# Decoder layer on one core: query and key tiles transposed by VectorE in 32x32 blocks, with the block rows moved through DRAM

## The chip, the cores and the metric

The kernel runs on one core of a Trainium2 chip. The metric is device time of one execution in microseconds (us); lower is better.

## What is computed

One decoder layer over 256 tokens of width 2048, in float32. One wide projection gives queries and keys of two attention branches (8 heads of 128 each, so four column groups of 1024), values, gates and a small indexer.

```python
h = rms_norm(x, norm_gain)
proj = einsum('bsd,dn->bsn', h, w_in)
qa, ka, va, ga, qi, ki, wi, qb, kb, vb, gb, ma, mb = split(proj)
qa, ka = (apply_rope(rms_norm(t, gain), cos, sin) for t, gain in ((qa, a_q_gain), (ka, a_k_gain)))
qb, kb = (apply_rope(rms_norm(t, gain), cos, sin) for t, gain in ((qb, b_q_gain), (kb, b_k_gain)))
# A: keys chosen by the indexer's top 64, softmax, values;  B: difference of two softmaxes
x = x + (sigmoid(ma) * (oa * silu(ga) @ w_o_a) + sigmoid(mb) * (ob * silu(gb) @ w_o_b)) @ w_out
```

The attention products contract over the 128 numbers of a head, so roped queries and keys, which come out of the projection with tokens on partitions, must be transposed to have the head's numbers on partitions.

## The kernel before

The input projection runs in column chunks of 512 (`CW`), each in 8 units; a unit is two 128-row slices of the weights. Every weight tile is split into a high and a low part in order to keep float32 accuracy: SyncE loads `raw` (512 KB a unit, four slots), ScalarE writes `hi` (`make_hi`, line 819), VectorE writes `lo` (`make_lo`, line 1068), and TensorE runs twelve matmuls of 512 columns a unit (lines 527 to 529), three for each of two slices and two row tiles. `make_hi` for unit u+4 is issued in place of unit u, and waits until TensorE has finished unit u, whose slot it takes; `make_lo` follows it on VectorE; TensorE needs it at the start of unit u+4. The orders on all engines are written out by hand, with counters (semaphores) between them.

Chunks 0 to 2 are the indexer's, chunks 3 to 10 (`C_QK` up to `C_V`) are the queries and keys of A and B, two chunks for each of the four groups. While TensorE works on chunk c, the other engines finish chunk c-1:

- ScalarE, place i = 0: `qk_chunk` drains PSUM into `stage` (line 832), then takes eight sums of squares, writing junk to `swapped` (line 856).
- GpSimd: `root` makes the reciprocal roots `r_h` (lines 453, 455).
- VectorE, i = 1, 2, 3: `norm_rope` scales `stage` (line 1101), makes the cosine and sine products into `roped` and `swapped` (lines 1084, 1088) and adds them (line 1092, `rope_done`).
- TensorE, i = 6: `transpose_roped` waits for `rope_done`, and transposes eight 128x128 blocks of `roped` into two PSUM banks (line 569).
- ScalarE, i = 7: `qkT_out` copies them from PSUM to their homes; VectorE, i = 7: `qk_lo_out` writes the low parts (line 1151).

The work on chunk 10 falls into chunk 11, the first of the value chunks. The value buffer `v` is filled from chunk 12 on; its last half of row tile 0 (columns 1024 to 2047) only from chunk 14 on. From chunk 12 on, ScalarE and VectorE also work on the indexer's scores, for which TensorE does a few small products. GpSimd's only work from chunk 4 to chunk 11 is `root`, once a chunk; it issues no transfers.

Of the kernel before, what the change touches and what calls it, by code (L numbers as in the profile page):

```python
# [26 lines left out]
F32 = mybir.dt.float32  # L27
# [17 lines left out]

CW = 512
X_CUTS = (0, 1, 2, 4, 6, 8, 10, 12, 14, 16)
X_FRONT = KT + HD // 2
# [85 lines left out]
def build_layer(nc, x, x_columns, positions, w_in, a_q_gain, a_k_gain, b_q_gain, b_k_gain,  # L134
# [4 lines left out]
    with ExitStack() as ctx:  # L139
# [49 lines left out]

        K_LO, Q_LO, K_FIRST = slice(0, S), slice(S, S + P), slice(S + P, CW)  # L190

        def of_map(t, part, home):
# [26 lines left out]
        swapped = sb("swapped", [P, RT, CW])  # L219
        swapped_r = sb("swapped_r", [P, RT, CW], F32R, at=swapped_at)  # L220

        QB_COLS = 3 * P
# [86 lines left out]

        h_squares, r_h_ready, rope_done = sem("h_squares"), sem("r_h_ready"), sem("rope_done")  # L310
        qk_transposed, qkT_ready, qk_lo_ready = sem("qk_transposed"), sem("qkT_ready"), sem("qk_lo_ready")

# [112 lines left out]
        def _(pool):  # L425
# [89 lines left out]
        def _(pe):  # L515
# [43 lines left out]

            def transpose_roped(n, blocks=4):  # L560

                pe.wait_ge(rope_done, n + 1)
                if not isinstance(n, int) or n > 0:
# [6 lines left out]
                if isinstance(n, int) and n == C_QK - 1:  # L570
# [25 lines left out]
            for c in range(2, C_QK + 2):  # L596
                for i in range(CK):
                    if (c, i) == (2, 0):
                        pe.wait_ge(ident_ready, 1)
                        transpose_roped(0, IDX_BLOCKS[0])  # L600
                    if c >= 2 and i == 6:
                        transpose_roped(c - 1, IDX_BLOCKS[c - 1] if c <= C_QK else 4)
                    w_in_unit(c, i, chunk_bank(c), chunk_width(c))
            with pe.Fori(0, 3) as pair:
                for turn in range(2):
                    c = pair * 2 + (C_QK + 2 + turn)
                    for i in range(CK):
                        if i == 6:
                            transpose_roped(c - 1)
                        w_in_unit(c, i, chunk_bank(C_QK + 2 + turn))  # L610

            def index_scores(c):

                eight = INDEX_CHUNKS.index(c)
                if eight == 0:
                    pe.wait_ge(qkT_ready, C_V)
                    pe.wait_ge(qk_lo_ready, C_V)
                else:
                    pe.wait_ge(idx_relu, 8)
# [50 lines left out]
            for c in range(C_V, C_O):  # L670
                for i in range(CK):
                    u = c * CK + i
                    if c == C_V and i == 6:
                        transpose_roped(C_V - 1)
                    if c in INDEX_CHUNKS and i == 1:
# [3 lines left out]
                    if U_A <= u < U_B:  # L679
                        h, step = divmod(u - U_A, 4)  # L680
                        if step == 0:
                            if h < 2:
                                pe.wait_ge(idx_relu, IDX_HEADS)
                                pe.wait_ge(qkT_ready, C_V)
                            else:
# [103 lines left out]
        def _(act):  # L789
# [69 lines left out]

            def qkT_out(n):  # L860

                act.wait_ge(qk_transposed, n + 1)
                four = ps[:, T0:T0 + 2, :].rearrange("p a (b s) -> p a b s", b=2)
                if (n - C_QK) // 2 % 2 == 0:
                    activation(of_blocks(n, slice(P, S), qk_hi), four[:, :, :, P:S], ACT.Copy)
                    activation(of_blocks(n, slice(0, P), qkT), four[:, :, :, 0:P], ACT.Copy).then_inc(qkT_ready, 1)
                else:
                    activation(of_blocks(n, slice(0, S), qk_hi), four, ACT.Copy)
                    activation(of_four(n, K_FIRST, m), four[:, :, :, 0:P], ACT.Copy).then_inc(qkT_ready, 1)

# [31 lines left out]
            for c in range(1, C_QK + 2):  # L902
                for i in range(CK):
# [16 lines left out]
                    if (c, i) == (2, 1):  # L920
                        index_T_out(0)
                    if c >= 2 and i == 7:
                        (index_T_out if c <= C_QK else qkT_out)(c - 1)
# [22 lines left out]
            for c in range(C_V, C_O):  # L946
                for i in range(CK):
                    u = c * CK + i
                    if i == 0:
# [8 lines left out]
                        else:  # L958
# [4 lines left out]
                                     ACT.Sigmoid if c == C_O - 1 else ACT.Copy)  # L963
                    if c == C_V and i == 7:
                        qkT_out(c - 1)
                    h = index_head(c, i)
                    if h is not None:
# [3 lines left out]
                        else:  # L971
                            act.wait_ge(rope_done, C_V)
                        for (bank, at), to in zip(index_homes(INDEX_CHUNKS[h // 8], h), (slice(0, P), slice(P, QB_COLS))):
# [65 lines left out]
        def _(dve):  # L1039
# [35 lines left out]
            def rope_products(n, width, cos_of, sin_of, rows, cols=CW):  # L1075
# [3 lines left out]
                                         for t in (stage, roped, swapped))  # L1079
                if 0 in rows and not (isinstance(n, int) and n == 0):  # L1080
                    dve.wait_ge(qk_transposed, n)
                for r in rows:
                    c_tab = cos_of(r).unsqueeze(1).to_broadcast([P, heads, width])
# [48 lines left out]
            def index_lo_out(n):  # L1132
# [8 lines left out]
                ins.then_inc(qk_lo_ready, 1)  # L1141

            def qk_lo_out(n):

                dve.wait_ge(qkT_ready, n + 1)
                four = ps[:, T0:T0 + 2, :].rearrange("p a (b s) -> p a b s", b=2)
                if (n - C_QK) // 2 % 2 == 0:
                    cols, to = slice(P, S), of_four(n, Q_LO, m_r)
                else:
                    cols, to = slice(0, S), of_four(n, K_LO, m_r)  # L1150
                tt(to, four[:, :, :, cols], of_blocks(n, cols, qk_hi).bitcast(F32),
                   ALU.subtract).then_inc(qk_lo_ready, 1)

# [16 lines left out]
            for c in range(1, C_QK + 2):  # L1170
                for i in range(CK):
# [10 lines left out]
                    if c == C_QK + 1 and 1 <= i <= 3:  # L1182
                        norm_rope(c - 1, 0, i - 1)
                    if (c, i) == (2, 1):
                        index_lo_out(0)
                    if c >= 2 and i == 7:
                        (index_lo_out if c <= C_QK else qk_lo_out)(c - 1)
# [31 lines left out]
            for c in range(C_V, C_O):  # L1219
                for i in range(CK):  # L1220
                    u = c * CK + i
                    if c == C_V and 1 <= i <= 3:
                        norm_rope(c - 1, 3, i - 1)
                    if c == C_V and i == 7:
                        qk_lo_out(c - 1)
                    h = index_head(c, i)
# [186 lines left out]
```

## Time and profile before

| | |
|---|---|
| median of 3 runs | 798.28 us (797.91 to 798.45) |
| profiled execution, first to last instruction | 796.4 us |
| TensorE busy | 792.7 us |
| VectorE busy | 481.5 us |
| ScalarE busy | 418.4 us |
| GpSimd busy | 46.8 us |
| DMA | 152.92 MB, mean 192 GB/s |

The profile is of one execution. Busy time is the sum of the engine's instruction times; consecutive matmuls overlap, so one is shown as longer than the distance from its start to that of the next. "Idle before" of a group is time in which the engine stood still just ahead of it, with what ended that. A timeline row gives the start, the length, the engine, the line and what it writes from what.

### The profile page before, as it was taken

The page shows a single profiled execution, that of the slowest core. Times are in us where ns is not written, and L with a number is a line of the kernel's source. Part 1 is how long each engine was busy: PE and PEld are TensorE (multiplying, and loading weights), DVE is VectorE, ACT ScalarE, POOL GpSimd, SP SyncE. Part 2 cuts the span into 40 slices and gives each one's busy share as a digit, 9 for nine tenths or more (in the row PEclk, how much of TensorE's full clock was granted, in tenths as well). Part 3 has the DMA queues.
Part 4 walks back from the last instruction along what each step waited for, and adds up shares of the span by engine and source line. Part 5 has one row for each costly group of instructions (what it writes and reads, how often), then busy time and mean ns, then how long its engine had stood idle before and what let it go on. Part 6 is the DMA issues. An engine that isn't in the chain of part 4 may idle for free.

```text
span 796.4 us, 10773 instructions
## 1 busy us (share of the span) xinstructions
PE 792.7 (100%) x3810; PEld 667.3 (84%) x3810; DVE 481.5 (60%) x663; ACT 418.4 (53%) x670; POOL 46.8 (6%) x70
## 2 busy tenths in 40 slices
PE   9999999999999999999999999999999999999998
PEld 9998888888888888888888888888888888888887
DVE  7677766666677554668656455555455566665453
ACT  7574556665555454556465554555575444443431
POOL 4341000000000000000000000000000000000000
PEclk9999999999999999999999999999999999999999
DMA  9986665666666565666655665655665855555563
GB/s 316 313 264 198 186 187 168 183 199 180 199 187 187 171 194 162 196 189 193 177 154 173 166 176 161 185 160 172 173 185 182 293 195 184 185 194 189 187 194 122
DMA packets 81082, 152.92 MB, mean 192 GB/s; under 512 B 5136, under 2 KB 12944, under 8 KB 80784
## 3 DMA queue, kind: packets, MB, share of 16 engines
q1 hardware_dynamic: 80752, 152.06, 62.8%
q8 instruction: 25, 0.41, 0.2%
q10 hardware_dynamic: 288, 0.30, 0.1%
q14 instruction: 17, 0.14, 0.0%
HBM read 150.25 MB, written 2.10 MB: 191 GB/s over the span
## 4 chain that ended last, share of the span: by engine, by line
PE 97%; ACT 1%; DMA 1%; SPq 0%; issue 0%; DVE 0%; ACTq 0%
PE ps L527 30%; PE ps L529 30%; PE ps L528 29%; PE ps L538 2%; PE ps L569 1%; PE ps L580 1%; DMA raw<-in_w_in 1%; PE ps L638 0%; PE ps L749 0%; PE ps L748 0%; PE ps L747 0%; PE ps L646 0%; ACT L938 0%; ACT L832 0%; ACT g L832 0%; PE ps L626 0%
## 5 line engine op out<-in xcount | busy, mean ns | idle before, releaser
L1068 DVE TENSOR_TENSOR lo<-raw,hi 128x1024 fp32r<-128x1024 f32 (+2 forms) x279 | 335.2, 1204 | 290.2 <-ACT hi L819 288.4
L819 ACT ACTIVATE hi<-raw 128x1024 fp32r<-128x1024 f32 (+2 forms) x277 | 287.1, 1040 | 337.4 <-PE ps L529 323.8
L527 PE MATMUL ps<-hi,hT_hi 128*128 128x512 f32 (+2 forms) x936 | 364.3, 389 | 0.0
L529 PE MATMUL ps<-hi,hT_lo 128*128 128x512 f32 (+2 forms) x936 | 361.1, 386 | 0.0
L528 PE MATMUL ps<-lo,hT_hi 128*128 128x512 f32 (+2 forms) x936 | 360.8, 385 | 0.0
L529 PEld LDWEIGHTS ps<-hi,hT_lo 128*128 128x128 f32 x936 | 175.7, 188 | 35.1
L528 PEld LDWEIGHTS ps<-lo,hT_hi 128*128 128x128 f32 x936 | 175.8, 188 | 32.9
L527 PEld LDWEIGHTS ps<-hi,hT_hi 128*128 128x128 f32 x936 | 175.7, 188 | 33.0
L527 PE MATMUL ps<-hi,ogT_hi 128*128 128x512 f32 x128 | 50.1, 391 | 0.0
L529 PE MATMUL ps<-hi,ogT_lo 128*128 128x512 f32 x128 | 49.8, 389 | 0.0
L528 PE MATMUL ps<-lo,ogT_hi 128*128 128x512 f32 x128 | 49.8, 389 | 0.0
L453 POOL TENSOR_SCALAR small<-small 128x8 f32<-128x8 f32 (+1 forms) x13 | 2.8, 212 | 504.2 <-ACT stage L999 318.4
L529 PEld LDWEIGHTS ps<-hi,ogT_lo 128*128 128x128 f32 x128 | 24.0, 188 | 5.0
L528 PEld LDWEIGHTS ps<-lo,ogT_hi 128*128 128x128 f32 x128 | 24.0, 188 | 4.9
L527 PEld LDWEIGHTS ps<-hi,ogT_hi 128*128 128x128 f32 x128 | 24.0, 188 | 4.9
L938 ACT ACTIVATE roped<-stage,small 128x128 f32<-128x128 f32 (+1 forms) x32 | 14.3, 446 | 13.0 <-DVE small L1206 13.0
L856 ACT ACTIVATE swapped<-stage 128x128 f32<-128x128 f32 x64 | 18.9, 297 | 0.3
L455 POOL TENSOR_TENSOR small<-small,half 128x8 f32<-128x8 f32 (+1 forms) x13 | 16.6, 1281 | 1.1
L1088 DVE TENSOR_TENSOR swapped<-stage,g 128x256 f32<-128x256 f32 (+2 forms) x44 | 16.2, 409 | 0.0
L1084 DVE TENSOR_TENSOR roped<-stage,g 128x512 f32<-128x512 f32 (+2 forms) x22 | 14.5, 660 | 0.0
L1092 DVE TENSOR_TENSOR roped<-roped,swapped 128x1024 f32<-128x1024 f32 (+2 forms) x11 | 12.3, 1121 | 0.0
L856 ACT ACTIVATION_READ_ACCUMULATOR swapped<-stage 128x1 f32 x64 | 12.0, 188 | 0.0
(167 smaller groups left out, 484.5 us busy)
## 6 DMA issues: line engine op xcount, KB each, us to landing
raw<-in_w_in SPq DMA_DIRECT2D x192, 512.0 KB, 3.8
raw<-in_w_out SPq DMA_DIRECT2D x32, 512.0 KB, 4.3
raw<-in_w_o_a SPq DMA_DIRECT2D x16, 512.0 KB, 3.7
raw<-in_w_o_b SPq DMA_DIRECT2D x16, 512.0 KB, 3.6
raw<-in_w_in SPq DMA_DIRECT2D x13, 384.0 KB, 5.3
raw<-in_w_in SPq DMA_DIRECT2D x8, 336.0 KB, 5.3
x_own<-in_x SPq DMA_DIRECT2D x4, 512.0 KB, 6.4
g<-in_x SPq DMA_DIRECT2D x1, 2048.0 KB, 10.3
```

The lines of the kernel that those rows point to most:

```text
L455: return tt(out, mean, half[:, 0:width], ALU.pow)
L527: mm(o, a_hi, w_hi[:, j], start=first and j == 0, stop=False)
L528: mm(o, a_hi, w_lo[:, j], start=False, stop=False)
L529: ins = mm(o, a_lo, w_hi[:, j], start=False, stop=j == 1 and last)
L538: ins = mm(ps[:, chunk_bank(c) + r, 0:IDX_W[0]], stationary[:, 2 * unit_k + j, r * P:(r + 1) * P], moving[:, u % RING, j, 0:IDX_W[0]], sta ...
L819: activation(hi[:, slot, :, 0:width], raw[:, slot, :, 0:width], ACT.Copy).then_inc(hi_ready, 1)
L856: ins = activation(swapped[:, r, at], stage[:, r, at], ACT.Square, accum_out=ss_h[:, j:j + 1])
L938: ins = activation(probs[buf][:, at], masked[buf][:, at], ACT.Exp, scale=SCALE, bias=neg_max[:, j:j + 1], accum_out=sum_p[:, j:j + 1])
L1068: tt(lo[:, slot, :, 0:width], raw[:, slot, :, 0:width], hi[:, slot, :, 0:width].bitcast(F32), ALU.subtract).then_inc(lo_ready, 1)
L1084: mark(tt(cos_out[:, r], src[:, r], c_tab, ALU.mult))
L1088: mark(tt(sin_out[:, r, :, half_b], src[:, r, :, other], s_tab, ALU.mult))
L1092: tt(roped[:, :, 0:cols], roped[:, :, 0:cols], swapped[:, :, 0:cols], ALU.add).then_inc(rope_done, 1)
```

## The change

For chunks 3 to 10 the TensorE transposes go. In their place, after the last step of `norm_rope` (i = 3), VectorE transposes the 128x1024 tile `roped` in blocks of 32x32 into `swapped` (`turn`), one instruction a chunk. This turns every block but leaves it in its block row. GpSimd then writes `swapped` to a DRAM buffer (one transfer of 512 KB), waits until it has landed, waits until the landing place is free, and reads it back in four transfers of 128 KB that put the block rows in their places; the result lies in the last half of `v`'s row tile 0. `qkT_out` and `qk_lo_out` read from there in place of PSUM, one chunk later than before (ScalarE at i = 2, VectorE at i = 4 of the chunk after; for the last chunk both at i = 0 of chunk 12). For the second group of each pair, the keys, one instruction over both row tiles becomes two. ScalarE's squares, which write `swapped`, wait until the write to DRAM has landed. The indexer's transposes (chunks 0 to 2) stay on TensorE.

```diff
+        turned_home = nc.dram_tensor("turned", (P, RT * CW), F32, kind="Internal").ap()
+        turned_rows = turned_home.rearrange("(q j) (c n) -> c j q n", j=BLOCK, c=P // BLOCK)
+        landing = v[:, 0, A_W:2 * A_W]
...
             for n in range(8):
                 pool.wait_ge(h_squares, n + 1)
                 root(r_h, ms_h, ss_h, HD, 8, NORM_EPS).then_inc(r_h_ready, 1)
+                pool.wait_ge(qk_turned, n + 1)
+                pool.dma_start(turned_home, swapped[:, :, :].rearrange("p r n -> p (r n)")).then_inc(turned_kept, 16)
+                pool.wait_ge(turned_kept, 16 * n + 16)
+                if n == 0:
+                    pool.wait_ge(lam_sums, 1)
+                    pool.wait_ge(qk_transposed, C_QK)
+                else:
+                    pool.wait_ge(qk_lo_ready, C_QK + n)
+                for c in range(P // BLOCK):
+                    to = landing[c * BLOCK:(c + 1) * BLOCK, :]
+                    pool.dma_start(to.rearrange("j (q n) -> j q n", q=P // BLOCK), turned_rows[c]).then_inc(turned_back, 16)
...
                     for i in range(CK):
-                        if i == 6:
-                            transpose_roped(c - 1)
                         w_in_unit(c, i, chunk_bank(C_QK + 2 + turn))
...
                 act.wait_ge(chunk_out, n + 1)
+                if n > C_QK:
+                    act.wait_ge(turned_kept, 16 * (n - C_QK))
                 for r in range(RT):
...
             def qkT_out(n):
-                act.wait_ge(qk_transposed, n + 1)
+                act.wait_ge(turned_back, 64 * (n - C_QK) + 64)
...
             for c in range(C_QK + 2, C_V):
                 for i in range(CK):
                     if i == 0:
                         qk_chunk(c - 1, chunk_bank(c - 1))
-                    if i == 7:
-                        qkT_out(c - 1)
+                    if i == 2:
+                        qkT_out(c - 2)
...
+            def turn(n):
+                dve.wait_ge(rope_done, n + 1)
+                nc.vector.transpose(swapped[:, :, :].rearrange("p r n -> p (r n)"), blocks_of(roped)).then_inc(qk_turned, 1)
...
-                    if i == 7:
-                        qk_lo_out(c - 1)
+                    if i == 3:
+                        turn(c - 1)
+                    if i == 4:
+                        qk_lo_out(c - 2)
```

## Rows read from the trace of the kernel before

**Rows 1.** The page: busy time of the engines, and TensorE's granted clock.
```profile
PE 792.7 (100%) x3810; PEld 667.3 (84%) x3810; DVE 481.5 (60%) x663; ACT 418.4 (53%) x670; POOL 46.8 (6%) x70
PEclk9999999999999999999999999999999999999999
```
**Rows 2.** The page: the chain of work that ended last, by engine.
```profile
PE 97%; ACT 1%; DMA 1%; SPq 0%; issue 0%; DVE 0%; ACTq 0%
```
**Rows 3.** All waits of TensorE: us in total, times, longest.
```profile
PE ps L586 <- PEq L1403: 0.8, 1, 0.8
```
**Rows 4.** Timeline of TensorE: start, us; the transposes of three chunks.
```profile
93.22 0.79 PE L569 MATMUL ps<-ident_r,roped_r 128*128 128x128 f32 x8
...
115.73 0.80 PE L569 MATMUL ps<-ident_r,roped_r 128*128 128x128 f32 x8
116.37 0.46 PE L527 MATMUL ps<-hi,hT_hi 128*128 128x512 f32 x1
116.67 0.39 PE L528 MATMUL ps<-lo,hT_hi 128*128 128x512 f32 x1
...
250.81 0.80 PE L569 MATMUL ps<-ident_r,roped_r 128*128 128x128 f32 x8
```
**Rows 5.** Timeline of ScalarE, chunks 11 and 12: start, us; in brackets idle before.
```profile
237.00 0.31 ACT L856 ACTIVATE swapped<-stage 128x128 f32<-128x128 f32 x1
...
239.36 1.99 ACT L819 ACTIVATE hi<-raw 128x1024 fp32r<-128x1024 f32 x2
242.91 1.06 ACT L819 ACTIVATE hi<-raw 128x1024 fp32r<-128x1024 f32 x1 [1.56 <-PE ps L529]
245.63 1.06 ACT L819 ACTIVATE hi<-raw 128x1024 fp32r<-128x1024 f32 x1 [1.66 <-PE ps L529]
...
258.23 1.25 ACT L832 ACTIVATE v<-ps,small 128x512 f32<-128x512 f32 x2
```
**Rows 6.** Groups of instructions, 91 to 253 us: busy us, mean ns, idle before.
```profile
L569 PE MATMUL ps<-ident_r,roped_r 128*128 128x128 f32 x64 | 6.4, 244 | 0.0
```
**Rows 7.** Timeline of VectorE in chunk 11.
```profile
241.58 1.22 DVE L1101 TENSOR_TENSOR stage<-stage,small 128x1024 f32<-128x1024 f32 x1
242.72 1.22 DVE L1068 TENSOR_TENSOR lo<-raw,hi 128x1024 fp32r<-128x1024 f32 x1
243.85 0.69 DVE L1084 TENSOR_TENSOR roped<-stage,g 128x512 f32<-128x512 f32 x1
...
246.40 1.22 DVE L1068 TENSOR_TENSOR lo<-raw,hi 128x1024 fp32r<-128x1024 f32 x1
247.54 1.22 DVE L1092 TENSOR_TENSOR roped<-roped,swapped 128x1024 f32<-128x1024 f32 x1
248.68 2.35 DVE L1068 TENSOR_TENSOR lo<-raw,hi 128x1024 fp32r<-128x1024 f32 x2
```
**Rows 8.** Timeline of GpSimd in chunk 11.
```profile
239.54 0.20 POOL L453 TENSOR_SCALAR small<-small 128x8 f32<-128x8 f32 x1 [20.60 <-ACT swapped L856]
239.82 1.64 POOL L455 TENSOR_TENSOR small<-small,half 128x8 f32<-128x8 f32 x1
```
**Rows 9.** Transfers by line: count, KB each, median us from issue to landing.
```profile
raw<-in_w_in SPq DMA_DIRECT2D x192, 512.0 KB, 3.8
raw<-in_w_in SPq DMA_DIRECT2D x13, 384.0 KB, 5.3
out<-g SPq DMA_DIRECT2D x3, 512.0 KB, 5.6
sub_gain<-in_b_subln_gain SPq DMA_DIRECT2D x1, 128.0 KB, 4.8
out<-g SPq DMA_DIRECT2D x1, 128.0 KB, 1.9
```
**Rows 10.** Timeline of SyncE's queue: start and us of one issue.
```profile
42.38 0.47 SPq L387 DMA_DIRECT2D v<-in_lambda_k  x1
```
**Rows 11.** Windows: engines' busy us, granted clock, DMA share, GB/s.
```profile
251.00:257.00 6.00, 6.00 (x32) 5.03 (x31) 2.48 (x3) 3.51 (x4) 0.00 (x0) 1.00 0.84 258
20.00:40.00 20.00, 20.00 (x120) 19.97 (x120) 14.00 (x21) 12.00 (x19) 6.66 (x14) 1.00 0.96 312
```

More of the change, by code:

```diff
@@ L46 @@
 CW = 512
+BLOCK = 32
 X_CUTS = (0, 1, 2, 4, 6, 8, 10, 12, 14, 16)
@@ L190, in build_layer @@
         K_LO, Q_LO, K_FIRST = slice(0, S), slice(S, S + P), slice(S + P, CW)
+        K_LO_0, K_LO_1 = slice(0, P), slice(P, S)
         def of_map(t, part, home):
@@ L220, in build_layer, with blocks_of, columns_of, by_blocks @@
         swapped_r = sb("swapped_r", [P, RT, CW], F32R, at=swapped_at)
+        turned_home = nc.dram_tensor("turned", (P, RT * CW), F32, kind="Internal").ap()
+        turned_rows = turned_home.rearrange("(q j) (c n) -> c j q n", j=BLOCK, c=P // BLOCK)
+        def blocks_of(t):
+            return t[:, :, :].rearrange("p r (b c i) -> p c (r b) i", c=P // BLOCK, i=BLOCK)
+        landing = v[:, 0, A_W:2 * A_W]
+        def columns_of(r):
+            return landing.rearrange("p (q r a b i) -> p r a b q i", q=P // BLOCK, r=RT, a=2, i=BLOCK)[:, r]
+        def by_blocks(t):
+            return t.rearrange("p a b (q i) -> p a b q i", i=BLOCK)
         QB_COLS = 3 * P
@@ L558, in w_in_unit, with transpose_roped @@
                     unit(c * CK + i, i % RING, 2 * i, hT_hi, hT_lo, bank, i == 0, i == CK - 1, width)
-            def transpose_roped(n, blocks=4):
+            def transpose_roped(n, blocks):
                 pe.wait_ge(rope_done, n + 1)
-                if not isinstance(n, int) or n > 0:
+                if n > 0:
                     pe.wait_ge(qkT_ready, n)
@@ L569, in transpose_roped @@
                         ins = nc.tensor.transpose(o.bitcast(F32R), roped_r[:, r, b * P:(b + 1) * P], ident_r[:, :])
-                if isinstance(n, int) and n == C_QK - 1:
+                if n == C_QK - 1:
                     for r in range(RT):
@@ L600, in _ @@
                         transpose_roped(0, IDX_BLOCKS[0])
-                    if c >= 2 and i == 6:
-                        transpose_roped(c - 1, IDX_BLOCKS[c - 1] if c <= C_QK else 4)
+                    if 2 <= c <= C_QK and i == 6:
+                        transpose_roped(c - 1, IDX_BLOCKS[c - 1])
                     w_in_unit(c, i, chunk_bank(c), chunk_width(c))
@@ L615, in index_scores @@
                 if eight == 0:
-                    pe.wait_ge(qkT_ready, C_V)
-                    pe.wait_ge(qk_lo_ready, C_V)
+                    pe.wait_ge(qkT_ready, C_QK)
+                    pe.wait_ge(qk_lo_ready, C_QK)
                 else:
@@ L672, in _ @@
                     u = c * CK + i
-                    if c == C_V and i == 6:
-                        transpose_roped(C_V - 1)
                     if c in INDEX_CHUNKS and i == 1:
@@ L684, in _ @@
                                 pe.wait_ge(qkT_ready, C_V)
+                                pe.wait_ge(qk_lo_ready, C_V)
                             else:
@@ L860, in qkT_out @@
             def qkT_out(n):
-                act.wait_ge(qk_transposed, n + 1)
-                four = ps[:, T0:T0 + 2, :].rearrange("p a (b s) -> p a b s", b=2)
+                act.wait_ge(turned_back, 64 * (n - C_QK) + 64)
                 if (n - C_QK) // 2 % 2 == 0:
-                    activation(of_blocks(n, slice(P, S), qk_hi), four[:, :, :, P:S], ACT.Copy)
-                    activation(of_blocks(n, slice(0, P), qkT), four[:, :, :, 0:P], ACT.Copy).then_inc(qkT_ready, 1)
-                else:
-                    activation(of_blocks(n, slice(0, S), qk_hi), four, ACT.Copy)
-                    activation(of_four(n, K_FIRST, m), four[:, :, :, 0:P], ACT.Copy).then_inc(qkT_ready, 1)
+                    activation(by_blocks(of_blocks(n, slice(P, S), qk_hi)), columns_of(1), ACT.Copy)
+                    activation(by_blocks(of_blocks(n, slice(0, P), qkT)), columns_of(0),
+                               ACT.Copy).then_inc(qkT_ready, 1)
+                else:
+                    for r in range(RT):
+                        activation(by_blocks(of_blocks(n, slice(r * P, (r + 1) * P), qk_hi)), columns_of(r), ACT.Copy)
+                    activation(by_blocks(of_four(n, K_FIRST, m)), columns_of(0), ACT.Copy).then_inc(qkT_ready, 1)
             def index_T_out(n):
@@ L921, in _ @@
                         index_T_out(0)
-                    if c >= 2 and i == 7:
-                        (index_T_out if c <= C_QK else qkT_out)(c - 1)
+                    if 2 <= c <= C_QK and i == 7:
+                        index_T_out(c - 1)
                     make_hi_ahead(c, i)
@@ L963, in _ @@
                                      ACT.Sigmoid if c == C_O - 1 else ACT.Copy)
-                    if c == C_V and i == 7:
-                        qkT_out(c - 1)
+                    if (c, i) in ((C_V, 2), (C_V + 1, 0)):
+                        qkT_out(c - 2)
                     h = index_head(c, i)
@@ L971, in _ @@
                         else:
-                            act.wait_ge(rope_done, C_V)
+                            act.wait_ge(qk_turned, 8)
                         for (bank, at), to in zip(index_homes(INDEX_CHUNKS[h // 8], h), (slice(0, P), slice(P, QB_COLS))):
@@ L1079, in rope_products @@
                                          for t in (stage, roped, swapped))
-                if 0 in rows and not (isinstance(n, int) and n == 0):
+                if 0 in rows and 0 < n <= C_QK:
                     dve.wait_ge(qk_transposed, n)
+                if 0 in rows and n > C_QK:
+                    dve.wait_ge(turned_kept, 16 * (n - C_QK))
                 for r in rows:
@@ L1141, in index_lo_out @@
                 ins.then_inc(qk_lo_ready, 1)
+            def turn(n):
+                dve.wait_ge(rope_done, n + 1)
+                nc.vector.transpose(swapped[:, :, :].rearrange("p r n -> p (r n)"), blocks_of(roped)).then_inc(qk_turned, 1)
             def qk_lo_out(n):
                 dve.wait_ge(qkT_ready, n + 1)
[L1146 to L1152, printed above, removed]
+                for r, part in ((1, Q_LO),) if (n - C_QK) // 2 % 2 == 0 else enumerate((K_LO_0, K_LO_1)):
+                    ins = tt(by_blocks(of_four(n, part, m_r)), columns_of(r),
+                             by_blocks(of_blocks(n, slice(r * P, (r + 1) * P), qk_hi)).bitcast(F32), ALU.subtract)
+                ins.then_inc(qk_lo_ready, 1)
             dve.wait_ge(x_landed[0], 16)
@@ L1183, in _ @@
                         norm_rope(c - 1, 0, i - 1)
+                    if c == C_QK + 1 and i == 3:
+                        turn(c - 1)
                     if (c, i) == (2, 1):
                         index_lo_out(0)
-                    if c >= 2 and i == 7:
-                        (index_lo_out if c <= C_QK else qk_lo_out)(c - 1)
+                    if 2 <= c <= C_QK and i == 7:
+                        index_lo_out(c - 1)
                     make_lo_ahead(c, i)
@@ L1192, in _ @@
                         norm_rope(c - 1, (c - 1 - C_QK) // 2, i - 1)
-                    if i == 7:
-                        qk_lo_out(c - 1)
+                    if i == 3:
+                        turn(c - 1)
+                    if i == 4:
+                        qk_lo_out(c - 2)
                     make_lo_ahead(c, i)
@@ L1223, in _ @@
                         norm_rope(c - 1, 3, i - 1)
-                    if c == C_V and i == 7:
-                        qk_lo_out(c - 1)
+                    if c == C_V and i == 3:
+                        turn(c - 1)
+                    if (c, i) in ((C_V, 4), (C_V + 1, 0)):
+                        qk_lo_out(c - 2)
                     h = index_head(c, i)
```

1 line of the change is left out of this document (added).

## Prediction

> **What bounds the kernel now.** First the page: TensorE is busy for 792.7 of 796.4 us, at the full granted clock throughout [rows 1], and the chain that ended last is 97% TensorE [rows 2]. Then the question whether that is TensorE's own work or waiting that looks busy: its list of waits has one entry, 0.8 us at the start [rows 3]. So TensorE never stands still, and every instruction taken from it comes back in full as long as nothing else gets late. Then the timelines of one chunk show how close the others are: ScalarE waits for TensorE ahead of `make_hi` [rows 5], while VectorE, from 241.6 to 251.0, works without a gap [rows 7]. That stretch and GpSimd's new transfers are where the change can lose.
>
> **What goes: eight groups of eight transposes.** Their busy time is 6.4 us [rows 6], but matmuls overlap, so I cost them by distance. Groups start at 93.22 and 250.81, seven chunks apart [rows 4]: 22.51 us a chunk. A unit without transposes takes 245.63 - 242.91 = 2.72 us, by the two `make_hi` that TensorE releases [rows 5], so eight units take 21.76. A group costs 22.51 - 21.76 = 0.75 us, eight of them 6.0 us. Read within one group, from the first transpose to the second matmul after it, 116.67 - 115.73 = 0.94 less one matmul's 0.23 (2.72 / 12) leaves 0.71, or 5.7 us in all. I take 6.0, with 5.7 and 6.4 as ends. The waits that went with the transposes (`rope_done` and two others) cost nothing before [rows 3]. A page rates this differently: the Trainium skill, "VectorE: DVE Perf Modes", section "The three transpose paths", gives a TensorE transpose of 128x128 (in bf16) 390 ns; an estimate by it would be 64 x 0.39 = 25 us and 773 us. The trace disagrees: eight in a row cost 0.75 us here, because they run into each other.
>
> **What comes on VectorE.** No row shows a 32x32 transpose. Each pass over a 128x1024 tile costs 1.14 us of distance (241.58 to 242.72) [rows 7]; that is the low end. The high end is the four-part products over the same tile with their cut-up patterns, 243.85 to 246.40, 2.55 us. I take 1.2, since it is one pass with one input. Set chunk 11's start to 234.49 (250.81 - 6 x 2.72) and count from it. The sum `roped` ends at 248.7, `turn` then at about 249.9 (15.5 us into the chunk), the next `make_lo`, for unit 7, at 251.1 in place of 249.8. Then comes `qk_lo_out`, which moves here from i = 7 (one pass, about 1.3 us for keys as two halves, half that for queries), and `make_lo` for unit 8 ends at 253.6. TensorE needs these at 234.49 + 7 x 2.72 = 253.5 and 256.25. The smallest slack is 2.4 us, and 1.0 us even with a 2.55 us turn: no wait for TensorE. After that VectorE catches up.
>
> **What comes on ScalarE.** `qkT_out` costs two or three halves of about 0.5 us; at i = 2 ScalarE has 1.56 us of idle [rows 5], which just hides 1.1 to 1.6. If the cover is gone, `make_hi` for unit 6 gets late, but VectorE takes that one only at 246.40 and `make_hi` ends at 243.97, 2.4 us earlier. Zero.
>
> **What comes on GpSimd's queue, and who waits.** Five transfers a chunk, 1.05 MB. No row shows GpSimd issuing; I bound it by SyncE's transfers. Write to DRAM: 3.8 us (a 512 KB load) to 5.6 us (512 KB stored) [rows 9]; I take 5.6, a store too. Issue of one read: 0.47 us [rows 10] up to 1.9, the shortest landing of 128 KB [rows 9], if the engine is held until each is done. I take 0.47, nearer in kind, so 1.9 for four. Landing of the last read: 1.9 to 4.8; I take 4.8. The wait for `qk_lo_ready` ends at 18.0 into the chunk, inside the write. There are three deadlines, in us from the chunk's start:
> - ScalarE's squares of the next chunk need `swapped` free: the write lands at 15.5 + 5.6 = 21.1; the squares start at 237.00 - 234.49 = 2.5 into the next chunk, 24.3. Met by 3.2.
> - GpSimd's own next `root` is queued behind the reads, and VectorE's scaling behind `root`. It starts 5.05 into a chunk [rows 8], 26.8 here. So write plus four issues have 26.8 - 15.5 = 11.3 us; I count 5.6 + 1.9 = 7.5. Met by 3.8.
> - `qkT_out` in the next chunk comes behind `make_hi`, at 241.35 - 234.49 = 6.9 in, 28.6 here; the reads land at 15.5 + 7.5 + 4.8 = 27.8. Met by 0.8, and another 2.4 us cost nothing, as above.
> The last chunk has a nearer deadline: ScalarE gets to `qkT_out` right after the drain that ends at 259.5 [rows 5], or 258.8 without chunk 11's transposes, 24.3 from chunk 11's start. It waits 3.5 us for 27.8, copies, makes `hi`; VectorE's `lo` for unit 4 then ends near 32.0, and TensorE wants it at 21.8 + 4 x 2.72 = 32.6 at the earliest. Covered, narrowly.
>
> **What comes on the DMA engines.** 1.05 MB in the 12 us from turn to landing is 85 GB/s beside a mean of 192. Weight loads took 5.3 us where the DMA share was 0.96 at 312 GB/s [rows 9, 11]. The tightest load, issued as `lo` of unit 7 ends (251.1), would then land at 256.4; `make_hi` takes it when TensorE ends unit 7, near 256.5. Zero, with 2.4 us of VectorE slack behind it.
>
> **The sum.** The profiled execution spans 796.4; the median, 798.28, is 1.9 us above, for what lies around the span and for spread between executions; I leave that as it is. 796.4 - 6.0 = 790.4, plus 1.9: 792.3 us. With the ends 5.7 and 6.4, the runs' spread of 0.5 and about half a us for small waits: 791.4 to 793.4.
>
> **Rivals.**
> (a) GpSimd's queue becomes the clock (slower). From `root` to `root`, everything is one chain: scaling, products, sum, turn, write, issues. If write plus four issues take over 11.3 us by e, each chunk's rope gets later by e, and after 2.4 us of slack TensorE pays: 7e - 2.4. At 5.6 + 4 x 1.9 = 13.2, e is 1.9 and the loss 10.9: 803.2. It equals the gain at e = 1.2, write plus issues 12.5 us; above that the kernel is slower. For it: nothing shows what an issue costs GpSimd, whose power over eight numbers a partition takes 1.64 us [rows 8]. Against: it needs twice my price.
> (b) GpSimd's issue waits for VectorE to fall idle. After the turn VectorE is busy until about 20.3 (`lo` of units 7, 8, 9 and `qk_lo_out`). Were the write issued only then, it would land at 25.9, the reads be issued by 27.8, 1.0 after the deadline for `root`: 7 x 1.0 - 2.4 = 4.6, so 796.9. The Trainium skill, "SBUF — State Buffer", section "SBUF: two separate sides", has such a rule: descriptors of GpSimd's transfers are not written while VectorE runs an instruction in a two-port mode. No row here can show it, since GpSimd issues no transfer. For the chance I go by the rows alone: nothing in them holds one engine back while another works.
> (c) Only the last chunk's landing is late: with issues of 1.9 each the reads land at 33.5, 5.7 later than counted, of which some 3 us reach TensorE once: 795.3.
> (d) The transposes go, but TensorE then waits for `lo` as long: 798.3. Against: TensorE's list of waits, and the slack of 2.4.
>
> **How the numbers follow.** Forecast 0.72; (a) 0.12; (b) 0.07; (c) 0.07; (d) 0.02. About 0.2%, 1.6 us, is what a measurement can tell from no change. Faster: forecast and (c), 0.79. Within: (b) and (d), 0.09. Slower: (a), 0.12. The range runs from 791.4 to (c), 795.5, and holds 0.79.
>
> **What would show it.** Right: 64 transposes fewer in the group at line 569, no new entry in TensorE's waits, matmuls at the full clock; a turn of 1.1 to 2.6 us; GpSimd's `root` at about 5 us into each chunk; chunks 21.8 us apart. Wrong: TensorE waiting for `lo`, with chunk distances above 22.5 and `root` later in each chunk (a); the write issued well after the turn ended (b); one TensorE wait in chunk 12 (c). What would make it wrong first is the issue time on GpSimd, the one price without a row of its own kind.

## The result: 791.99 us, by the step that was forecast

The changed kernel takes 791.99 us (median of five runs, 791.62 to 792.34), the kernel before 798.28 (median of five, 797.91 to 799.36). The ratio is 0.9921, 95% interval 0.9911 to 0.9932. The forecast was 792.3, its own range 791.4 to 793.4, or to 795.5 with rival (c).

The page of the changed kernel, engines and TensorE's granted clock (compare [rows 1]), and the new queue:

```profile
PE 786.5 (100%) x3746; PEld 662.6 (84%) x3746; DVE 491.2 (62%) x675; ACT 419.1 (53%) x674; POOL 70.4 (9%) x110
...
PEclk9999999999999999999999999999999999999999
...
q0 software_dynamic: 2688, 8.39, 3.7%
```

TensorE has 64 instructions fewer and 6.2 us less of busy time; the span went from 796.4 to 790.2, by the same 6.2. VectorE has 9.7 us more, GpSimd 23.6 us more, and neither shows in the time. TensorE's list of all waits is what it was ([rows 3]; only the line number differs):

```profile
PE ps L617 <- PEq L1444: 0.8, 1, 0.8
```

GpSimd's timeline over one chunk: the root, the write to DRAM, the four reads, the next root (compare [rows 8]; in brackets what it waited for):

```profile
212.53 0.20 POOL L473 TENSOR_SCALAR small<-small 128x8 f32<-128x8 f32 x1 [5.20 <-ACT swapped L886]
212.81 1.66 POOL L475 TENSOR_TENSOR small<-small,half 128x8 f32<-128x8 f32 x1
223.32 0.62 POOL L530 DMA_DIRECT2D turned<-swapped  x1 [8.86 <-DVE swapped L1179]
226.94 2.19 POOL L539 DMA_DIRECT2D v<-turned  x4 [2.99 <-DMA turned<-swapped]
234.29 0.20 POOL L473 TENSOR_SCALAR small<-small 128x8 f32<-128x8 f32 x1 [5.16 <-ACT swapped L886]
```

From root to root it is 21.76 us, which is eight units of 2.72 and no transposes; before it was 22.51 [rows 4]. GpSimd stands idle for 5.2 us ahead of `root`, waiting for ScalarE's squares: its queue is not the clock. The new instructions by group (busy us, mean ns, idle before) and the transfers by line (count, KB each, median us to landing):

```profile
L539 POOL DMA_DIRECT2D v<-turned x32 | 17.6, 555 | 24.6 <-DMA turned<-swapped 24.6
...
L1179 DVE STREAM_TRANSPOSE swapped<-roped 128x1024 f32<-128x1024 f32 x8 | 10.0, 1247 | 0.3
...
L530 POOL DMA_DIRECT2D turned<-swapped x8 | 5.2, 648 | 70.8 <-DVE swapped L1179 70.8
```

```profile
raw<-in_w_in SPq DMA_DIRECT2D x192, 512.0 KB, 4.1
...
turned<-swapped POOLq DMA_DIRECT2D x8, 512.0 KB, 3.3
v<-turned POOLq DMA_DIRECT2D x32, 128.0 KB, 6.1
```

The two windows after the reads are issued (columns as in [rows 11]) show DMA engines with nothing left, a share of 1.04. Below them stand ScalarE's waits in the whole execution: 13.0 us for weights, and 4.8 us once for the last chunk's landing.

```profile
226.90:230.00 3.10, 3.10 (x16) 2.56 (x15) 1.33 (x2) 1.44 (x2) 2.19 (x4) 1.00 1.04 304
230.00:234.00 4.00, 4.00 (x20) 3.30 (x18) 1.23 (x1) 3.97 (x18) 0.00 (x0) 1.00 1.04 275
```

```profile
ACT hi L847 <- DMA raw<-in_w_in: 13.0, 14, 1.6
...
ACT qk_hi L899 <- DMA v<-turned: 4.8, 1, 4.8
...
ACT qk_hi L894 <- DMA v<-turned: 1.1, 3, 0.6
```

Most of the 13.0 us is not the change's: the kernel before waits 10.0 us for weights. In the stretch of the change, 85 to 280 us, it is 2.2 us, and none before:

```profile
ACT hi L847 <- DMA raw<-in_w_in: 2.2, 3, 0.8
```

None of these waits reaches TensorE. That leaves two questions. Is the gain really TensorE's time alone? And how much was hidden with room to spare, and how much only just?

### The profile page after: what moved, and what is told of

It reads as the page before. It is cut to its first block, busy times and chain, and to the rows that moved or that the text cites. A ratio compares the mean times of both kernels' runs of the same rounds, so it can differ in the third digit from the quotient of the medians.

```text
span 790.2 us, 10708 instructions
## 1 busy us (share of the span) xinstructions
PE 786.5 (100%) x3746; PEld 662.6 (84%) x3746; DVE 491.2 (62%) x675; ACT 419.1 (53%) x674; POOL 70.4 (9%) x110
## 4 chain that ended last, share of the span: by engine, by line
PE 98%; ACT 1%; issue 0%; DVE 0%; ACTq 0%
PE ps L558 30%; PE ps L559 30%; PE ps L560 30%; PE ps L569 3%; PE ps L611 1%; PE ps L617 1%; PE ps L667 0%; PE ps L776 0%; PE ps L775 0%; PE ps L777 0%; PE ps L675 0%; ACT L969 0%; ACT L860 0%; ACT g L860 0%; PE ps L655 0%; ACT hi L847 0%
## 5 line engine op out<-in xcount | busy, mean ns | idle before, releaser
L539 POOL DMA_DIRECT2D v<-turned x32 | 17.6, 555 | 24.6 <-DMA turned<-swapped 24.6
```

Of the source, the lines that this page charges most:

```text
L539: pool.dma_start(to.rearrange("j (q n) -> j q n", q=P // BLOCK), turned_rows[c]).then_inc(turned_back, 16)
```

## The experiments

**The transposes back, without use.** Eight transposes of the identity at the old place in chunks 4 to 11.

```diff
...
+                for b in range(4):
+                    for r in range(RT):
+                        o = ps[:, T0 + b // 2, (b % 2) * S + r * P:(b % 2) * S + (r + 1) * P]
+                        nc.tensor.transpose(o.bitcast(F32R), ident_r[:, :], ident_r[:, :])
...
```

> The changed kernel with eight transposes of the identity put back on TensorE at the old place (i = 6, chunks 4 to 11); nobody reads them. Theory (the gain is TensorE's time alone, all that is new is hidden): 8 x 0.75 = 6.0 us come back, 798.0 us, chunks 22.5 us apart, no new wait of TensorE. Rival (part of the gain comes from the waits and the PSUM traffic that left with the old transposes): under 795 us. Rival (TensorE has hidden spare time and the transposes were not what was saved): 792 us.

Measured: 798.2 us, 1.0001 of the kernel before (0.9992 to 1.0011). The whole gain is gone, and nothing else came with it: TensorE's list of waits still has its one entry of 0.8 us. Two groups in its timeline:

```profile
227.80 0.79 PE L614 MATMUL ps<-ident_r 128*128 128x128 f32 x8
...
250.31 0.80 PE L614 MATMUL ps<-ident_r 128*128 128x128 f32 x8
```

22.51 us apart, as before. So the 6 us are the time of 64 transposes on TensorE, and not the waits or the reads of PSUM by ScalarE and VectorE that left with them.

**The way through DRAM in the chunk of the turn itself.** The same work, with the copies at i = 7 of the same chunk, as the kernel before had them.

```diff
-                    if i == 2:
-                        qkT_out(c - 2)
+                    if i == 7:
+                        qkT_out(c - 1)
...
-                    if i == 4:
-                        qk_lo_out(c - 2)
+                    if i == 7:
+                        qk_lo_out(c - 1)
```

> The transposed tile is taken in the chunk of its own turn, as the kernel before did (ScalarE and VectorE at i = 7), and no longer one chunk later; the work is the same. Theory (the way through DRAM, 13.6 us from the turn's end to the landing, is hidden only by the later place): the chain turn, landing, copies, drain, squares, root, rope, turn closes within one chunk and takes about 30.5 us against 21.8 of TensorE, so some 8.7 us are lost in each of seven to eight chunks: about 855 us, with ScalarE waiting for the landing and TensorE for lo. Rival (the round trip is hidden anyway, by the four slots of weights): under 800 us.

Measured: 857.12 us, 1.0739 (1.0717 to 1.0760), close to the 855 expected. ScalarE's timeline has this in front of the copies:

```profile
225.18 0.63 ACT L894 ACTIVATE qk_hi<-v 128x512 fp32r<-128x512 f32 x1 [10.57 <-DMA v<-turned]
```

The round trip is long, and only the later place hides it: without it the kernel is 59 us slower than before. With so much waiting TensorE's granted clock fell too (0.974 in the mean of this execution); how much of the loss that makes was not separated.

**GpSimd held longer: two more powers, four more powers.** They stand behind the reads' issues, so only GpSimd's queue gets later. (`mark` and `settle` count an instruction and wait until it is done.)

```diff
+                for _ in range(2 if n < 7 else 0):
+                    mark(tt(ms_h, ms_h, half[:, 0:8], ALU.pow))
+                    settle()
```

> GpSimd makes two more powers over eight numbers after it has issued the four reads, in seven chunks: 2 x 1.74 = 3.5 us in which its queue is held. Theory (its queue is free 5.2 us before the next root is wanted): 792.0 us, root at the same place in each chunk. Rival (a) of the prediction with the edge nearer than that: each us over the edge costs 7 us in all, at most 7 x 3.5 = 24 us more.

Measured: 792.05 us, 0.9928 (0.9912 to 0.9945). As expected.

> Four more powers, 7.0 us on GpSimd's queue in each of seven chunks. Theory (5.2 us are free, the excess of 1.8 us adds up from chunk to chunk because root, rope, turn, write and issues are one chain, and the first 2.4 us are slack of lo): 7 x 1.8 - 2.4 = 10 us more, 802 us; root later by 1.8 us in each chunk after the slack is gone, chunks 23.5 us apart. Rival (the delay does not add up, each chunk starts anew): at most 1.8 us late once, under the slack, 792 us.

Measured: 807.57 us, 1.0122 (1.0102 to 1.0142), 15.6 us above the changed kernel, not 10. Its GpSimd timeline:

```profile
82.78 0.20 POOL L473 TENSOR_SCALAR small<-small 128x8 f32<-128x8 f32 x1 [18.68 <-ACT swapped L889]
...
203.56 0.20 POOL L473 TENSOR_SCALAR small<-small 128x8 f32<-128x8 f32 x1
203.84 1.64 POOL L475 TENSOR_TENSOR small<-small,half 128x8 f32<-128x8 f32 x1
214.27 0.63 POOL L530 DMA_DIRECT2D turned<-swapped  x1 [8.79 <-DVE swapped L1182]
217.84 2.20 POOL L539 DMA_DIRECT2D v<-turned  x4 [2.94 <-DMA turned<-swapped]
220.05 7.84 POOL L541 TENSOR_TENSOR small<-small,half 128x8 f32<-128x8 f32 x4
227.98 0.20 POOL L473 TENSOR_SCALAR small<-small 128x8 f32<-128x8 f32 x1
...
251.97 0.20 POOL L473 TENSOR_SCALAR small<-small 128x8 f32<-128x8 f32 x1
```

`root` has no wait ahead of it any more; the chain of rival (a) is the clock, 24.42 us from root to root here and 24.17 in the mean of seven (82.78 to 251.97). The four powers took 7.5 us in the mean, 7.84 here, where I had reckoned 7.0, so the mean excess is 24.17 - 21.76 = 2.4 us a chunk. Seven of them are 16.9 us, and the loss is 15.6: the delay adds up as rival (a) says, and the input was too small. But only 1.3 us come off where the rule takes off 2.4; with 2.4 it gives 14.5.

**VectorE held longer: two turns, four turns.** The turn is repeated in place.

```diff
+                for _ in range(1):
+                    mark(nc.vector.transpose(swapped[:, :, :].rearrange("p r n -> p (r n)"), blocks_of(roped)))
+                    settle()
                 nc.vector.transpose(swapped[:, :, :].rearrange("p r n -> p (r n)"), blocks_of(roped)).then_inc(qk_turned, 1)
```

> The 32x32 transpose on VectorE is made twice in each chunk, about 1.3 us more of VectorE a chunk. Theory (the lo of unit 7 ends 2.4 us before TensorE needs it, so 1.3 us more are covered): 792.0 us, TensorE without a new wait. Rival (VectorE is already at the limit): 8 x 1.3 = 10 us more, 802 us.

> The 32x32 transpose made four times in each chunk, about 3.9 us more of VectorE a chunk. Theory (slack 2.4 us): TensorE waits for lo 3.9 - 2.4 = 1.5 us in each of eight chunks, 12 us more, 804 us. If the slack were 1.3: 8 x 2.6 = 21, 813 us. If VectorE's time did not bear on TensorE at all: 792 us.

Measured: two turns 798.05 us, 0.9997 (0.9987 to 1.0006); four turns 819.68, 1.0270 (1.0249 to 1.0290). Both expectations fell. 1.28 us more on VectorE, where I had counted 2.4 us of slack, cost 6.1 us and with them the whole gain. The waits of TensorE and ScalarE with two turns say where it went:

```profile
PE ps L558 <- DVE lo L1099: 3.5, 3, 1.7
```

```profile
ACT hi L847 <- DMA raw<-in_w_in: 52.3, 29, 4.4
```

In the changed kernel the second was 13.0; from 85 to 280 us it is 40.3 against 2.2. The chain is best followed in a single chunk. VectorE, SyncE's queue and ScalarE of the changed kernel:

```profile
222.95 1.18 DVE L1099 TENSOR_TENSOR lo<-raw,hi 128x1024 fp32r<-128x1024 f32 x1
```

```profile
224.29 0.37 SPq L373 DMA_DIRECT2D raw<-in_w_in  x1
```

```profile
229.50 1.06 ACT L847 ACTIVATE hi<-raw 128x1024 fp32r<-128x1024 f32 x1 [1.66 <-PE ps L560]
```

The `lo` of unit 7 ends at 224.13; that frees the slot and SyncE issues the load of unit 11, which lands 4.4 us later, at 228.7. ScalarE takes it at 229.50, as soon as TensorE has finished unit 7, and drains the chunk behind it. The load was 0.8 us early; in the eight chunks it was 0.8 to 1.2. With two turns:

```profile
206.68 1.18 DVE L1099 TENSOR_TENSOR lo<-raw,hi 128x1024 fp32r<-128x1024 f32 x1
```

```profile
212.05 1.06 ACT L847 ACTIVATE hi<-raw 128x1024 fp32r<-128x1024 f32 x1 [3.28 <-DMA raw<-in_w_in]
213.02 1.25 ACT L860 ACTIVATE stage<-ps,small 128x512 f32<-128x512 f32 x2
```

The load is issued at 208.0 and lands after 4.0; ScalarE waits 3.28 us for it, in place of 1.66 for TensorE. Behind it in ScalarE's order stand the drain and the squares, so `root`, the rope, the turn and the next chunk's `lo` of unit 7 get late too. The chain closes on itself: `lo` of unit 7, load, `hi`, drain, squares, root, rope, turn, `lo` of unit 7. It must fit into a chunk's 21.76 us, and it never asks when TensorE needs that `lo`. The traces bear this out in numbers. With two turns, this `hi` starts 0.02 us after its load has landed in all eight chunks. From that landing to the next chunk's issue of the same load it is 17.84 us where nothing else waits (212.03 to 229.87, for one), and with a load of 4.0 to 5.0 us that is over 21.76 each time; in three chunks, where ScalarE waits for further loads on the way, it is 18.2 to 19.5. With one turn the same way takes 16.55, and with loads of 4.0 to 4.5 us it fits.

**Two turns, an eighth of the bytes.** The same waits and as many transfers, 64 KB and 16 KB each from the second chunk on.

```diff
-                pool.dma_start(turned_home, swapped[:, :, :].rearrange("p r n -> p (r n)")).then_inc(turned_kept, 16)
+                moved = RT * CW if n == 0 else P
+                pool.dma_start(turned_home[:, 0:moved],
+                               swapped[:, :, :].rearrange("p r n -> p (r n)")[:, 0:moved]).then_inc(turned_kept, 16)
...
-                    pool.dma_start(to.rearrange("j (q n) -> j q n", q=P // BLOCK), turned_rows[c]).then_inc(turned_back, 16)
+                    part = slice(0, S if n == 0 else BLOCK)
+                    pool.dma_start(to.rearrange("j (q n) -> j q n", q=P // BLOCK)[:, :, part],
+                                   turned_rows[c][:, :, part]).then_inc(turned_back, 16)
```

> The kernel with two turns a chunk (798.05 us, against 791.99 with one), in which GpSimd moves an eighth of the bytes from the second chunk on; the number of transfers and all waits stay. What it leaves out: seven eighths of the transposed tile in seven chunks keep old values. Theory now (the second turn puts off lo of unit 7, with it SyncE's load into that slot, and the load then runs into GpSimd's 1 MB on full DMA engines; ScalarE waits for it, 40 us in all, and the drain, the root and the rope get late with it): with the bytes gone the loads land in time, ScalarE's waits for raw fall from 40 to under 10 us, and the total is 792.0 to 793 us. Rival (the turn's time on VectorE itself is what TensorE waits for): 798 us as before.

Measured: 791.95 us, 0.9920 (0.9903 to 0.9938). The time is as expected; ScalarE's waits for weights fall only to 24.9 us in all (16.5 in this stretch, not under 10):

```profile
ACT hi L851 <- DMA raw<-in_w_in: 24.9, 18, 2.7
```

So one more turn costs time only together with GpSimd's bytes. The load behind `lo` of unit 7 now takes 3.6 to 3.9 us from the second chunk on; with the 17.84 us that is at most 21.77, so ScalarE waits for it and nothing adds up. Whether it is the write or the reads that make the load longer was not separated.

**Four turns, an eighth of the bytes.** The same edit with three more turns.

> Four turns a chunk (819.68 us with the full transfers), with an eighth of the bytes moved from the second chunk on; what it leaves out: seven eighths of the transposed tile in seven chunks keep old values. It splits the 27.7 us of the four turns into what VectorE's lateness costs by itself and what the late loads add on full DMA engines. Theory (lo of unit 7 has 2.4 us before TensorE needs it, three more turns take 3.9): 1.5 us in each of eight chunks, 804 us, and the other 16 us belong to the loads. If the loads had no part in it: 820 us. If the 2.4 us of slack were wrong too, and nothing waited: 792 us.

Measured: 813.6 us, 1.0190 (1.0169 to 1.0211). Neither theory's number: 6 of the 27.7 us go with the bytes, and 21.6 remain, more than the 12 of the 2.4 us rule. Not all of the 21.6 is VectorE's lateness itself. In both runs with four turns TensorE's granted clock fell to 0.50, the lower of its two levels (1.2 of 2.4 GHz), after stretches in which it had waited for `lo`. Two windows of the run with the full transfers (columns as in [rows 11]):

```profile
118.00:121.50 3.50, 1.48 (x7) 0.90 (x5) 3.43 (x4) 1.06 (x1) 0.12 (x1) 1.00 0.01 5
121.80:125.00 3.20, 2.76 (x7) 2.18 (x8) 3.20 (x5) 0.00 (x0) 0.29 (x2) 0.50 0.76 237
```

In such chunks TensorE, and not the load, is the last that `hi` waits for: it starts 0.3 to 1.2 us after its load has landed, 3.1 us in all with the full transfers and 2.3 us with an eighth. That is an estimate of what the clock adds. The executions of this run agree: the one with a mean clock of 0.998 took 811.3 us, the three with 0.994 took 813.5 to 814.7. With the chain in place of the 2.4 us rule the five runs with something put in behind the turn go together:

| put in ahead of `lo` of unit 7 | us a chunk | loss over 791.99, a chunk of eight | room left over |
|---|---|---|---|
| one more turn | 1.28 | 0.76 | 0.5 |
| four copies (below) | 2.47 | 1.96 | 0.5 |
| three more turns | 3.84 | 3.46 | 0.4 |
| one more turn, bytes / 8 | 1.28 | 0.00 | 1.3 or more |
| three more turns, bytes / 8 | 3.84 | 2.70 | 1.1 |

What is put in costs itself less some 0.45 us with the full transfers, less 1.1 or a little more without most of them. Less the clock's share, the two rows with three more turns have 0.8 and 1.4 us of room.

**The same VectorE time at another place.** First two passes of 640 numbers nobody reads, at i = 7, where VectorE waits for `hi`.

```diff
+                for _ in range(2):
+                    mark(tt(v1[:, 1088:1728], v1[:, 64:704], v1[:, 64:704], ALU.add))
+                    settle()
...
+                    if i == 7:
+                        two_passes()
```

> The changed kernel with two more passes of 640 numbers a partition on VectorE, some 1.7 us a chunk in seven chunks, made at i = 7, where VectorE waits 1.5 us for hi, and not behind the turn; nobody reads them. Theory (it is not VectorE's load that counts but what stands ahead of the lo, and so of the load, of unit 7): 792.0 us. Rival (VectorE is near its limit, any 1.3 us more a chunk costs 6 us): 798 us or more.

Measured: 792.33 us, 0.9926 (0.9908 to 0.9944). Then the two turns themselves, one `make_lo` later:

```diff
...
-                    if i == 3:
+                    if i == 4:
                         turn(c - 1)
...
```

> Both turns of the kernel with two (798.05 us), but one make_lo later: behind lo of unit 7 and not ahead of it, with the full transfers. Theory (what closes the chain is lo of unit 7, the load that SyncE issues behind it, ScalarE's hi of unit 11 and the drain behind that; the turns alone may come later, since root has 5 us to spare and the copies 2.4): the load goes out as early as before the change, 792.0 to 793 us, ScalarE's waits for raw well under the 40 us of the two turns ahead of lo. Rival (the time of the turns and of GpSimd's transfers behind them counts wherever it stands): 798 us or more, since everything on GpSimd's way comes 1.1 us later still.

Measured: 793.54 us, 0.9954 (0.9938 to 0.9970), with four runs at 792.4 to 793.5 and three at 795.4 to 795.9. The kernel before took 797.75 us beside it, so 4.2 of the gain's 6.3 us are kept where the two turns ahead of `lo` keep none, though VectorE does the same work and GpSimd's way starts 1.1 us later still. ScalarE's and TensorE's waits in the stretch from 85 to 280 us:

```profile
ACT qk_hi L899 <- DMA v<-turned: 15.6, 4, 8.6
ACT qk_hi L894 <- DMA v<-turned: 9.7, 4, 3.7
...
ACT hi L847 <- DMA raw<-in_w_in: 6.6, 5, 2.0
...
PE ps L558 <- DVE lo L1099: 1.5, 1, 1.5
```

Waits for weights are down from 40 to 6.6 us. In their place stand those for the landings, 25.3 us in all; the longest is the last chunk's, 8.6 us, of which 1.5 us reach TensorE once. That is rival (c), called up by the later turn. Whether the runs near 795.5 are those in which it is longest stays open.

**Copies behind the turn.**

```diff
+                for _ in range(4):
+                    mark(nc.vector.tensor_copy(v1[:, 960:1792], v1[:, 64:896]))
+                    settle()
```

> VectorE makes four float32 copies of 832 numbers a partition, SBUF to SBUF, right behind the turn, while GpSimd issues the write to DRAM; nobody reads them. Rival (b) of the prediction (GpSimd's issue waits while VectorE runs an instruction that takes both ports): the issue takes 0.6 plus up to the copies' length, about 2 to 4 us, and the write lands later by as much; the total stays at 792 us as long as the copies together last under 2.4 us. Other reading (nothing on VectorE holds up the issue): 0.62 us as with no copies. The Trainium skill, SBUF — State Buffer, section SBUF: two separate sides, states the first of the two.

Measured: 807.65 us, 1.0123 (1.0103 to 1.0143); the total that I expected fell for the reason above. On the question it was made for, VectorE and GpSimd:

```profile
212.90 2.44 DVE L1181 COPY v<-v 128x832 f32<-128x832 f32 x4
```

```profile
213.28 0.93 POOL L530 DMA_DIRECT2D turned<-swapped  x1 [9.88 <-DVE swapped L1179]
```

The issue takes 0.93 us, not 0.62, and it is over at 214.21 while copies run until 215.34. The Trainium skill ("SBUF — State Buffer", section "SBUF: two separate sides") says that the issue is blocked by such an instruction; the run agrees in sign, at 0.3 us here. The four copies take 0.6 us each with gaps of 0.03 us, and the issue is over 0.13 us after the second has ended (214.08); whether one long copy would hold it to its end was not tried. Behind the plain turn, beside two-input passes without a gap, the issue took 0.62, so rival (b) does not occur in the changed kernel.

**The change carried on.** If a transpose costs TensorE 0.094 us and a round trip can be hidden, the 32 transposes of the gated head outputs can go the same way. Four rounds of 512 columns, the first two behind A's last head and a B head later, the others behind B's last head.

```diff
+            OG_TURNS = (U_B + 1, U_B + 9, U_OGT - 1, U_OGT + 3)
...
+                for r in range(RT):
+                    ins = nc.vector.transpose(
+                        og_from[n].rearrange("p (c r b i) -> p r c b i", c=P // BLOCK, r=RT, i=BLOCK)[:, r],
+                        g[:, r, n * CW:(n + 1) * CW].rearrange("p (b c i) -> p c b i", c=P // BLOCK, i=BLOCK))
+                ins.then_inc(og_turned, 1)
...
-                        for n in (first, first + 1):
-                            transpose_step(lambda b, r: g_r[:, r, (2 * n + b) * P:(2 * n + b + 1) * P], T0 + n % 2)
...
-                        split_hi_step(8 + n, ogT_hi, 2 * n, T0 + n % 2)
+                        act.wait_ge(og_back[n // 2], 64)
+                        activation(og_blocks(ogT_hi, n // 2, n % 2), og_columns(n // 2, n % 2),
+                                   ACT.Copy).then_inc(split_hi, 1)
```

> The change carried on: the gated head outputs (the 32 transposes ahead of the output projections) also go over VectorE's 32x32 blocks and GpSimd's transfers, in four rounds of 512 columns, which start as soon as heads are done: behind head 8 of A, a B head later, and two behind the last B head, whose way of 13.6 us is hidden by the eight units of the input projection before their parts are split. Theory: four groups of eight transposes, 0.75 us each, leave TensorE: 3.0 us, 789.0 us, no new wait of TensorE. Rival (the last two rounds land too late for the split steps at the 9th and 13th unit): ScalarE waits, and some of the 3 us or more comes back, 789 to 793 us.

Measured: 788.94 us, 0.9885 of the kernel before (0.9869 to 0.9902), 3.05 us under the changed kernel. It beats both. The page:

```profile
PE 783.0 (99%) x3714; PEld 658.8 (84%) x3714; DVE 495.6 (63%) x683; ACT 419.5 (53%) x674; POOL 81.2 (10%) x138
```

32 instructions fewer again, 3.5 us less of TensorE's busy time, and ScalarE waits for none of the new landings. TensorE's list of waits has one new entry, 0.6 us at the start (6.14 us into the span), far from the new transfers.

## Why the prediction was right, point by point

- **The gain.** 6.0 us by the distance between groups; 6.2 in the span, 6.3 in the medians, all of it back with idle transposes. The estimate of 25 us from the Trainium skill's 390 ns for each transpose ("VectorE: DVE Perf Modes", section "The three transpose paths") was off by a factor of four, as the rows had said.
- **The turn.** 1.2 us assumed, 1.25 measured, at the lower end.
- **GpSimd's queue.** Write: 5.6 us taken, 3.9 from the turn's end (223.03) to the first read's issue. Four issues: 1.9 taken, 2.19 measured. Together 6.1 in place of 7.5, of 11.3 allowed; 5.2 us are left, where I had 3.8. The root's place in the chunk is unchanged, and rival (a)'s rule was right where it was forced.
- **The landing.** 4.8 us for the last read taken; the four land in turn, and the last took 7.3 to 8.1. From the turn's end to the landing it is 13.1 to 13.7 us where I had 12.3; the faster write makes up for part of the slower read. `qkT_out` in the next chunk waited at most 0.6 us, and the last chunk's 4.8 us, where I had 3.5. "Covered, narrowly" held: no wait of TensorE.
- **The weight loads, the step that failed without showing.** The load behind `lo` of unit 7 was reckoned to land 0.1 us ahead of ScalarE; it was 0.8 us in the chunk above, where the load took 4.4 us and not 5.3. But I then wrote "Zero, with 2.4 us of VectorE slack behind it", and used those 2.4 us as room for a turn of 2.55 us. The 2.4 us are the distance to TensorE's need of that `lo`. The load behind it feeds ScalarE, whose next work is the drain on which the whole next chunk's chain hangs, and that lateness comes round. The true room is what the chain leaves of a chunk: 0.8 to 1.2 us by the loads' landings, some 0.5 by what the runs lost. Two turns together take 2.53 us, just the high end that I had allowed for one; at that price the time would have been 798.05, not 791.4 to 793.4, and outside the range. The bound of the turn's cost was right, what it would do was not. That the forecast held in spite of it is luck in this term: the turn came at the low end of its price.
- **The DMA engines.** I took the 0.96 share of the early stretch as the worst case; behind the reads the share is 1.04. The five weight loads issued between 222 and 232 us took 4.4 to 8.8 us, 6.3 in the median, against 5.3 taken, which moreover is that of loads of 384 KB [rows 9], not 512. The first of them, on which the chain hangs, took 4.4; it is issued ahead of the reads. For the longest (issued at 227.16) ScalarE waited, but TensorE did not:

```profile
235.98 1.06 ACT L847 ACTIVATE hi<-raw 128x1024 fp32r<-128x1024 f32 x1 [0.83 <-DMA raw<-in_w_in]
```

## What to carry to other kernels

Time on the engine that never waits can be bought with a round trip of 13 to 14 us, if its result is needed a whole stage later and the order is rewritten for that; the same transfer taken in its own stage costs ten times the gain. When an engine gets a new instruction, look not only for who needs its next result but also for what is issued when that result frees a buffer, and whether that transfer feeds the head of the next stage: a chain that closes on itself within a stage has only the room that its sum leaves of the stage, and what is over counts in every stage. Test the room with one more of what was added before trusting a sum in which it is hidden.

## What the runs showed of the hardware

- A 32x32-block transpose of 128x1024 float32 on VectorE takes 1.247 us, about as long as a two-input pass over the tile (1.22).
- A transfer's issue holds GpSimd for 0.55 us (read) or 0.63 us (write) of its queue; SyncE's take 0.37 of its own.
- 512 KB written land in 3.3 us. Four reads of 128 KB, issued one behind the other where the DMA share is 1.04, land in turn, in 6.1 us in the median; with 16 KB each it is 3.7. The Trainium skill ("DMA: Bandwidth & Descriptors", section "Anatomy of one DMA — SWDGE (gpsimd) path") fits a transfer by 2.0 us plus its bytes over 436 GB/s; an estimate by it is 3.2 us for the write, which the trace bears out, and 2.3 for a read, which the trace doesn't. Nor does it for the reads of 16 KB, where the estimate is 2.0 us; why was not tried.
- Eight 128x128 transposes in a row cost TensorE 0.75 us, 0.094 each, at the full granted clock.
- TensorE's granted clock was 1.00 in the changed kernel. In the runs with four turns it was 0.50 in stretches that followed waits for `lo` (1.48 us busy of 3.50 ahead of one), 0.987 and 0.994 in the mean of the executions.
